# Sparse attention's norm gains for queries and keys multiplied into the rotation's tables, on GpSimd, once per layer

**Profile.** One profiled execution on the slowest core, in us unless ns is written; L12 is line 12 of the kernel. 1 busy time (PEld: TensorE's weight loads), 2 busy tenths in 40 slices (PEclk: granted clock), 3 DMA queues, 4 the chain that ended last, 5 costly groups with the idle time before them and its releaser, 6 DMA issues.

```text
span 3703.6 us, 55820 instructions
## 1 busy us (share of the span) xinstructions
PE 3608.6 (97%) x23122; PEld 2998.2 (81%) x23122; DVE 1938.7 (52%) x3397; ACT 1497.7 (40%) x2673; POOL 1653.4 (45%) x936
## 2 busy tenths in 40 slices
PE   9999999999899999999999999999999999999999
PEld 8877888888788878888767888888888876788887
DVE  2356554344645544552676635543553396655552
ACT  3444333434433343333455343334333455534332
POOL 3114566421266635664322335663666322235664
PEclk9999999999999999999999999999999999999999
DMA  4103332311243234323210034323332320012332
GB/s 129 41 29 97 114 100 66 95 52 35 67 135 100 69 101 128 101 69 89 75 46 2 3 118 123 103 64 120 104 103 75 88 57 24 3 42 90 99 103 97
DMA packets 393405, 291.95 MB, mean 79 GB/s; under 512 B 17056, under 2 KB 355904, under 8 KB 393152
## 3 DMA queue, kind: packets, MB, share of 16 engines
q1 hardware_dynamic: 387728, 284.49, 25.2%
q10 hardware_dynamic: 5136, 2.70, 0.3%
q0 software_dynamic: 288, 1.18, 0.1%
HBM read 286.24 MB, written 2.10 MB: 78 GB/s over the span
## 4 chain that ended last, share of the span: by engine, by line
PE 83%; DVE 10%; ACT 4%; POOL 2%; issue 1%; ACTq 0%; DMA 0%; DVEq 0%; SPq 0%; POOLq 0%
PE ps L823 13%; PE ps L824 13%; PE ps L825 13%; PE ps L1052 4%; PE ps L1053 4%; PE ps L1054 4%; PE ps L955 3%; PE ps L952 3%; PE ps L954 3%; PE ps L1080 2%; PE ps L1612 2%; PE ps L1100 2%; PE ps L1089 1%; PE ps L1162 1%; PE ps L1227 1%
## 5 line engine op out<-in xcount | busy, mean ns | idle before, releaser
L3461 POOL TENSOR_TENSOR wl<-wraw,wh 128x1024 fp32r<-128x1024 f32 (+1 forms) x424 | 1025.7, 2424 | 1555.5 <-ACT wh L2776 1552.1
L823 PE MATMUL ps<-x_T,wh 128*128 128x512 f32 (+1 forms) x2224 | 850.3, 382 | 0.0
L824 PE MATMUL ps<-x_T,wh 128*128 128x512 f32 (+1 forms) x2224 | 849.0, 382 | 0.0
L825 PE MATMUL ps<-x_T,wl 128*128 128x512 f32 (+1 forms) x2224 | 849.0, 382 | 0.0
L2776 ACT ACTIVATE wh<-wraw 128x1024 fp32r<-128x1024 f32 (+1 forms) x424 | 445.8, 1052 | 763.1 <-PE ps L825 489.9
L823 PEld LDWEIGHTS ps<-x_T,wh 128*128 128x128 f32 x2224 | 418.7, 188 | 81.4 <-POOL wl L3461 0.7
L824 PEld LDWEIGHTS ps<-x_T,wh 128*128 128x128 f32 x2224 | 418.6, 188 | 80.5 <-issue 0.5
L825 PEld LDWEIGHTS ps<-x_T,wl 128*128 128x128 f32 x2224 | 418.6, 188 | 80.4
L2060 DVE TENSOR_TENSOR scr<-scr,ps 128x512 f32<-128x512 f32 x132 | 90.6, 686 | 465.8 <-ACT scr L2931 465.8
L1052 PE MATMUL ps<-wh,h_T 128*128 128x512 f32 x672 | 262.4, 390 | 0.2
L1053 PE MATMUL ps<-wl,h_T 128*128 128x512 f32 x672 | 261.5, 389 | 0.0
(11 more groups left out here) (822 smaller groups left out, 6876.7 us busy)
## 6 DMA issues: line engine op xcount, KB each, us to landing
wraw<-in_ffn_w_gate_dram SPq DMA_DIRECT2D x88, 512.0 KB, 3.9
wraw<-in_ffn_w_up_dram SPq DMA_DIRECT2D x88, 512.0 KB, 3.9
wraw<-in_w_in_dram SPq DMA_DIRECT2D x82, 512.0 KB, 3.7
wraw<-in_w_gate_dram SPq DMA_DIRECT2D x44, 512.0 KB, 3.9
wraw<-in_w_up_dram SPq DMA_DIRECT2D x44, 512.0 KB, 3.9
mix<-in_ffn_w_down_dram SPq DMA_DIRECT2D x20, 1024.0 KB, 6.8
arena<-in_ffn_w_down_dram SPq DMA_DIRECT2D x12, 1024.0 KB, 6.4
wraw<-in_ffn_w_down_dram SPq DMA_DIRECT2D x24, 512.0 KB, 3.7
```

The source lines that it names most:

```text
L823: mm(b[:, t0:t1], wh[:, k, :], xTh[:, k, t0:t1], k == 0, False)
L824: mm(b[:, t0:t1], wh[:, k, :], xTl[:, k, t0:t1], False, False)
L825: ins = mm(b[:, t0:t1], wl[:, k, :], xTh[:, k, t0:t1], False, k == 7)
L3461: tt(wl, raw_of(w), wh.bitcast(F32), ALU.subtract).then_inc(*g.sig("w", "lo", w))
```

**Old kernel.**

| | before |
|---|---|
| median of 3 runs | 3707.87 us |
| profiled execution, its own time | 3705.42 us |
| its span in the trace | 3703.6 us |
| PE busy | 3608.6 us (97%) |
| DVE busy | 1938.7 us (52%) |
| ACT busy | 1497.7 us (40%) |
| POOL busy | 1653.4 us (45%) |
| the chain that ended last | PE 83%, DVE 10%, ACT 4%, POOL 2% |

**Task.**

```python
def rms_norm(x, g, eps=NORM_EPS):
    xf = x.astype(jnp.float32)
    y = xf * lax.rsqrt(jnp.mean(xf * xf, axis=-1, keepdims=True) + eps)
    return (y * g.astype(jnp.float32)).astype(x.dtype)

def rope(x, pos):
    ...
    xf = x.astype(jnp.float32)
    x1, x2 = xf[..., :half], xf[..., half:]
    return jnp.concatenate([x1 * cos - x2 * sin, x2 * cos + x1 * sin], axis=-1).astype(x.dtype)

def dsa_attention(pa, q_norm, k_norm):
    q, k, v, qi, ki, wi = split_cols(pa, ATT_SPLITS)
    pos = jnp.arange(L)
    q = rope(rms_norm(q.reshape(B, L, ATT_HEADS, HEAD_DIM), q_norm), pos)
    k = rope(rms_norm(k.reshape(B, L, ATT_KV_HEADS, HEAD_DIM), k_norm), pos)
    ...
```

**Modification.** Two new tables per layer, one for queries and one for keys, hold the four products of cosine or sine with the half of the gain that goes with it. GpSimd makes them with eight multiplications of 128x128, after its `use(13)`, and signals once after the last. VectorE no longer multiplies by the gain; its rotation takes the four tables in place of cosine and sine, and waits for that signal ahead of the first query tile's rotation. The tables lie in a part of the arena that the projections fill later.

```diff
+        turn_c = [cut(1024 + 512 * k, 512, "p (a t n) -> p a t n", a=4, t=4) for k in range(2)]
...
             def rope(x1, x2, cs, sn, tmp, *key):
+                turn(x1, x2, (cs, sn, sn, cs), tmp, *key)
+
+            def turn(x1, x2, by, tmp, *key):
+
                 a, b_, c_, d_ = tmp
-                tt(a, x1, cs, ALU.mult)
-                tt(b_, x2, sn, ALU.mult)
-                tt(c_, x1, sn, ALU.mult)
-                step(tt(d_, x2, cs, ALU.mult))
+                tt(a, x1, by[0], ALU.mult)
+                tt(b_, x2, by[1], ALU.mult)
+                tt(c_, x1, by[2], ALU.mult)
+                step(tt(d_, x2, by[3], ALU.mult))
...
                     step(tt(qx, qx, bc(rr2[:, 8 * j:8 * j + 8].unsqueeze(2), [P, 8, 64]), ALU.mult))
-                    step(tt(qx, qx, bc(rows["qn"].unsqueeze(1), [P, 8, 64]), ALU.mult))
-                    rotate(qx, j)
+                    tm = [scr[a][:, 256 * (j % 2):256 * (j % 2) + 256].rearrange("p (h d) -> p h d", h=8) for a in range(4)]
+                    v.wait_ge(*at("dsa", "turn", l))
+                    turn(qx[:, :, 0:32], qx[:, :, 32:64],
+                         [bc(turn_c[0][:, a, j, :].unsqueeze(1), [P, 8, 32]) for a in range(4)], tm)
...
-                step(tt(kx, kx, bc(rows["kn"].unsqueeze(1), [P, 8, 64]), ALU.mult))
...
-                rope(k4[:, :, :, 0:32], k4[:, :, :, 32:64], bc(rope_c.unsqueeze(2), [P, 4, 2, 32]),
-                     bc(rope_s.unsqueeze(2), [P, 4, 2, 32]), tm)
+                turn(k4[:, :, :, 0:32], k4[:, :, :, 32:64],
+                     [bc(turn_c[1][:, a].unsqueeze(2), [P, 4, 2, 32]) for a in range(4)], tm)
...
                 use(13)
                 masks, summed, stock = set(), set(), Stock(l)
 
+                g.wait_ge(*at("pb2", l))
+                for k, gain in enumerate((rows["qn"], rows["kn"])):
+                    for a, (tab, o) in enumerate(((rope_c, 0), (rope_s, 32), (rope_s, 0), (rope_c, 32))):
+                        ins = tt(turn_c[k][:, a], tab, bc(gain[:, o:o + 32].unsqueeze(1), [P, 4, 32]), ALU.mult)
+                ins.then_inc(*g.sig("dsa", "turn", l))
```

**Effect.** Change in run time: +0.24%.

| | before | after |
|---|---|---|
| median | 3703.14 us (20 runs, 3694.39 to 3707.95) | 3710.44 us (20 runs, 3702.33 to 3724.69) |
| ratio, 95% interval | | 1.0024 (1.0014 to 1.0033) |
| profiled execution, its own time | 3705.42 us | 3724.69 us |
| its span, mean granted clock | 3703.6 us, 0.992 | 3722.9 us, 0.986 |

A forecast was written before the change was run, and what follows sets the result against it. VectorE was taken to bound the kernel where the change acts. An 11.3 us wait, less removed gains and contention, left it 4.2 us later per layer; two layers lose about 8 us: 3716 us, range 3706 to 3723.

The forecast's parts named there:

- The wait and its length: Ahead of the first query rotation, VectorE waits for GpSimd's tables from 1803.2 to about 1814.5 us, 11.3 us late.
- the two tiles: GpSimd's last two of 15 weight tiles, ahead of the products: start at 1806.01, released by ScalarE, 4.8 us undisturbed.
- What is given back: Query heads on VectorE: gains removed and 4.2 us of earlier contention falling into the wait leave it 4.2 us later.
- The key's saving: Key's gain multiplication on VectorE: 0.7 us saved, behind the chain's turn to ScalarE, helping only part of it.
- The way to the other side: Late start made up in the mixer's later slack; five multiplications saved, some 3.6 us per layer: 3701 us; faster, chance 0.10.
- The level: Whole kernel's forecast time: 3716 us, with two layers losing about 8 us.

**Why the forecast of about 8 us slower was right.**

**The main cause.** GpSimd makes the tables behind all 15 weight tiles, so VectorE waits 11.05 us per layer for them, on the path that holds up ScalarE (8.29 us of idle time in place of 4.50) and TensorE (3.53 us in place of none). Making the same tables two weight tiles earlier, in a stretch in which GpSimd was idle anyway, took the kernel from 3710.44 us to 3701.46, level with the 3702.42 us of the runs beside it without the change.

**The wait and its length.** The prediction read the order of GpSimd's program against the start times in the trace, and put VectorE's late start at 11.3 us. It measured 11.05. Its parts held: the two tiles took 4.76 us undisturbed (4.8 forecast), the eight products 3.39 us (3.7 forecast from half of a 784 ns operation).

**What is given back.** The prediction counted four gains of 0.72 us and 4.2 us of contention that fell into the wait, and came to 4.2 us late per layer. Before the change, four VectorE operations were stretched by GpSimd in this stretch (2.78, 2.77, 2.66 and 2.41 us); after, two (2.51 and 2.65 us). That is 4.3 us less. So 11.05 - 2.88 - 4.33 = 3.84 us, and the trace shows 3.78 at the reciprocal for the keys. With the wait kept but the gains left on VectorE, the delay was 6.72 us per layer and the kernel took 3718.98 us: the removed gains are worth their 2.9 us per layer, but only as a part repayment.

The Trainium skill, in "SBUF — State Buffer", section "Who interferes with whom", says that VectorE and GpSimd share a pair of ports to SBUF, the memory on the chip, under an exclusive lock, and that a VectorE instruction with two SBUF inputs contends there with a GpSimd instruction that reads SBUF. The trace agrees: an operation of 0.69 us took 2.78 us beside a GpSimd subtraction of about 2.4 us. Where both engines had short operations both were stretched: with the products added but not waited for, the eight took 5.39 us in place of 3.39, and VectorE's operations up to 0.68 in place of 0.42.

**The key's saving.** The prediction said that the gain saved on the keys, 0.7 us, comes behind the point where ScalarE takes the chain over, and helps only part of it. It helped nothing. VectorE reached its next wait for ScalarE sooner, but ScalarE came no sooner, so VectorE waited longer: before

```profile
1835.89 0.75 DVE L2388 SCALAR_TENSOR_TENSOR arena<-scr,arena 128x512 f32<-128x512 f32 x1 [0.86 <-ACT scr L3130]
```

and after

```profile
1842.48 0.75 DVE L2393 SCALAR_TENSOR_TENSOR arena<-scr,arena 128x512 f32<-128x512 f32 x1 [1.58 <-ACT scr L3136]
```

The idle time grew by 0.72 us, just what the gain had cost.

**The way to the other side.** It was named as a late start made up in later slack. The delay was not made up at the mixer's head: the first step of the top-k selection came 3.8 and 3.6 us late in the two mixers. In the profiled executions it did vanish by the end of the first mixer (354.0 us before, 353.9 after), but the execution before had the lower clock in that mixer's second half, 0.95 against 0.97.

**The level.** The forecast of 3716 us was about 8 us above a base of 3707.87 us, the median of three runs. Twenty runs put the base at 3703.14 us, so the difference was right and the level 5.6 us too high.

**What it left out.** The prediction had no term for TensorE's clock. After the change TensorE stood still for 3.53 us in both mixers, waiting for the delayed VectorE, and as that wait ended its granted clock fell, to 0.56 in one and to 0.62 and 0.50 in the other; before the change it was 1.00 there. With the wait kept and the gains left on VectorE, TensorE's wait was 6.46 us, and the clock stayed low for longer, 0.50 and 0.51 for 6 us in the first mixer. Runs of both kernels with the same mean granted clock of 0.991 differ by 5.6 us (3709.3 us, mean of five with the change; 3703.7, mean of seven without it, taken later), and the median clock fell from 0.992 to between 0.990 and 0.991. So some 3 us of the measured 8.9, as an estimate, go with the clock. That 8 us of pure delay were forecast and 8.9 measured is in part luck: the delay in the trace came to 7.4 us, and the interval, 5.2 to 12.2 us, holds both.

**What stays open.** The changed kernel scatters more, 3702 to 3725 us against 3694 to 3708, and its slow runs are those with a low clock: 3721.9 to 3724.7 us at 0.986 and 0.987, 3702.3 to 3704.5 at 0.993. The slowest execution, which is the one profiled, had 0.92 in the second half of its second mixer. That the wait calls forth such stretches later in the mixer too, and not only where it ends, is not shown.

**What to carry to other kernels.**

Before work is moved to an idle engine, look up in the trace when that engine's program reaches the place and when the first reader will want the result; busy shares say nothing of that. Engines run their own programs in order, so a small job placed behind a wait for a third engine inherits that wait, and here a place two weight tiles earlier decided between a loss of about 9 us and none. Work taken from an engine pays only up to the next place where it waits for another: the 0.72 us saved on the keys became 0.72 us of idle time.

**What the runs showed of the hardware that had not been expected.**

GpSimd's products of 128x128 took 465 ns each alone and 640 ns each (medians) beside VectorE's multiplications, which went from 0.42 to 0.68 us meanwhile. Run beside each other the two streams still took less than one after the other: 5.39 us for eight products beside one rotation and two multiplications of VectorE, against 3.39 and 3.70 us alone (2.26 for the rotation, twice 0.72). A VectorE operation of 128x8 with one tensor as input took 1.96 us in place of 0.17 beside a GpSimd subtraction in the kernel with the early tables, and ended with it: a tiny operation can be stretched almost as much as a large one (1.79 us, against 2.09 us for one of 128x512).

In the changed kernel's first mixer TensorE's granted clock was 1.00 up to a wait of 3.53 us and 0.56 soon behind it, with matmuls of 0.63 us in place of 0.39; in the mixers without that wait it was 1.00 in the same stretch.
